# A fourth buffer of exponentials in the rotary table's room, and another order of the last tile's normalizations

## The diff under test

`NP` becomes 4. Step n with n % 4 = 3 writes its exponentials into `rgain`, read as bf16, and so the reload of the rotary table for the next tile waits for the last value product of the attention, and stands in SyncE's queue behind the copies of the `bg` and `pr` weights to DRAM. In the last tile VectorE makes the normalized blocks 0 and 1 and evicts their transposes right after the first two additions, ahead of the additions of blocks 2 and 3. TensorE transposes blocks 0 and 1, computes three (before: two) chunks of the gate and up products on their 256 columns, in PSUM banks 0 to 5, and then transposes blocks 2 and 3 (before: block 3 alone; block 2 stood ahead of the chunks).

```diff
--- before.py
+++ after.py
@@ -25,7 +25,7 @@
 SC_A = 0.125
 SC_M = 128.0 ** -0.5
 GROUPS = 68
-NP = 3
+NP = 4
 SOLO = 28
 MAGIC = 1597463007.0
 
@@ -200,7 +200,7 @@
         QO = sb("QO", [128, 4, TT], BF16)
         QmO = sb("QmO", [128, 4, TT], BF16)
         gmT = sb("gmT", [128, 4, TT], BF16)
-        mx = sb("mx", [128, NP, 1024], BF16)
+        mx = sb("mx", [128, 3, 1024], BF16)
         htok = sb("htok", [128, 4, D], BF16)
         junk = sb("junk", [128, D], BF16)
         fin = [sb(f"fin{i}", [128, 2, 512], F32) for i in range(2)]
@@ -240,6 +240,12 @@
                 fin[1][:, :, :].rearrange("p a n -> p (a n)")]
         sqb = [yb[:, 0:512], yb[:, 512:1024], AT[:, 20:22, :].rearrange("p a n -> p (a n)").bitcast(F32), sqq]
 
+        def prob(n):
+
+            if n % NP < 3:
+                return mx[:, n % NP, :]
+            return rgain[:, :, :].rearrange("p b n -> p (b n)").bitcast(BF16)
+
         def mkv(k):
             return QO[:, k, :] if k < 4 else QmO[:, k - 4, :]
 
@@ -361,7 +367,8 @@
                 if k0 == 0 and n0 == 0:
                     if j % 2 == 0:
                         loaded("wu" if up else "wg", 0 if t == 1 else t, j // 2)
-                    take(*ring_of(t), ("u" if up else "g", t, j), end)
+                    take(*(("E", [0, 1, 2, 3, 4, 5]) if t == NA + NB - 1 and j < 3 else ring_of(t)),
+                         ("u" if up else "g", t, j), end)
                 p = bank("u" if up else "g", t, j)
                 key = ("wu" if up else "wg", 0 if t == 1 else t, j // 2)
                 c = j % 2
@@ -522,7 +529,7 @@
                         i.then_inc(s["sc"], T.up("sc", tb, g, x))
                 if g:
                     for x, (h, kb) in enumerate(steps_of(g - 1)):
-                        n = step_no(tb, g - 1, x) % NP
+                        n = step_no(tb, g - 1, x)
                         if not kb:
                             o = 2 * h if kb is None else 2 * h + 1
                             if o and kb is None:
@@ -535,11 +542,11 @@
                             for o, w in ((6, Vm), (7, None)):
                                 for a in range(2):
                                     i = e.matmul(ps[:, o, :], lhsT=ones[:, :] if w is None else w[:, a, h * 128:(h + 1) * 128],
-                                                 rhs=mx[:, n, a * 512:(a + 1) * 512], start=(a == 0), stop=(a == 1))
+                                                 rhs=prob(n)[:, a * 512:(a + 1) * 512], start=(a == 0), stop=(a == 1))
                         else:
                             for a in range(2):
                                 i = e.matmul(ps[:, 6 + a, :], lhsT=V[:, kb, a * 64:a * 64 + 128],
-                                             rhs=mx[:, n, a * 512:(a + 1) * 512], start=(kb == 0), stop=(kb == 31))
+                                             rhs=prob(n)[:, a * 512:(a + 1) * 512], start=(kb == 0), stop=(kb == 31))
                         i.then_inc(s["pv"], T.up("pv", tb, g - 1, x))
 
             def gates(tb, q, k0, k1, ring, bufs):
@@ -656,17 +663,18 @@
                 merge(tb)
                 wo(tb)
             name, t = ("x2", NB - 1), NA + NB - 1
-            for b in range(3):
-                transposes(name, b, "T4", [4, 5, 6, 7])
+            for b in range(2):
+                transposes(name, b, "T4", [0, 1])
             e.wait_ge(s["hT"], T.at("hT", name, 1))
-            for j in range(2):
+            for j in range(3):
                 gate_up(t, j, 0, 8, False, ("silu", t, j), 0, 256)
                 gate_up(t, j, 0, 8, True, ("at", t, j), 0, 256)
-            transposes(name, 3, "T4", [4, 5, 6, 7])
+            for b in range(2, 4):
+                transposes(name, b, "T5", [6, 7])
             e.wait_ge(s["hT"], T.at("hT", name, 3))
             for j in range(NJ):
-                gate_up(t, j, 0, 8, False, ("silu", t, j), 256 if j < 2 else 0)
-                gate_up(t, j, 0, 8, True, ("at", t, j), 256 if j < 2 else 0)
+                gate_up(t, j, 0, 8, False, ("silu", t, j), 256 if j < 3 else 0)
+                gate_up(t, j, 0, 8, True, ("at", t, j), 256 if j < 3 else 0)
             for b in range(4):
                 down(t, b, 0, 44)
 
@@ -804,7 +812,7 @@
                         e.wait_ge(s["pv"], T.at("pv", *pv_of[n - NP]))
                     pv_of.append((tb, g, x))
                     b = slot["sc", tb, g, x]
-                    e.activation(out=mx[:, n % NP, :], in_=ps[:, b:b + 2, :].rearrange("p a n -> p (a n)"),
+                    e.activation(out=prob(n), in_=ps[:, b:b + 2, :].rearrange("p a n -> p (a n)"),
                                  func=AF.Exp, scale=SC_M if kb is None else SC_A).then_inc(s["ex"], T.up("ex", tb, g, x))
                 outputs(tb, g)
 
@@ -1390,14 +1398,17 @@
                 merge(tb)
                 for b in range(4):
                     add_wo(tb, b)
-                    if b in (2, 3):
+                    if tb < NB - 1 and b in (2, 3):
                         tok_x2(tb, b - 2)
+                    if tb == NB - 1 and b == 1:
+                        tok_x2(tb, 0)
+                        tok_x2(tb, 1)
+                        evict(("x2", tb), 0, hT, 16)
+                        evict(("x2", tb), 1, hT, 16)
             tb, t = NB - 1, NA + NB - 1
-            evict(("x2", tb), 0, hT, 16)
             tok_x2(tb, 2)
-            evict(("x2", tb), 1, hT, 16)
+            evict(("x2", tb), 2, hT, 16)
             tok_x2(tb, 3)
-            evict(("x2", tb), 2, hT, 16)
             evict(("x2", tb), 3, hT, 16)
             for j in range(NJ):
                 glu(t, j)
@@ -1437,7 +1448,7 @@
 
             def load_rope(kind, n, before):
                 if before is not None:
-                    ev = ("kvr", before[1], 1) if before[0] == "k" else ("qr", before[1], 3)
+                    ev = ("kvr", before[1], 1) if before[0] == "k" else ("pv", before[1], GROUPS - 1, 1)
                     e.wait_ge(s[ev[0]], T.at(*ev))
                 e.dma_start(out=rgain[:, :, :].rearrange("p b n -> p (b n)"), in_=rope[n]
                             ).then_inc(s["rope"], T.up("rope", kind, n, by=16))
@@ -1529,13 +1540,14 @@
                 if tb == 0:
                     for i in range(2):
                         keep("bg", i)
-                if tb + 1 < NB:
-                    load_rope("q", tb + 1, ("q", tb))
                 if tb == 0:
                     for i in range(2, 6):
                         keep("bg", i)
                     for i in range(6):
                         keep("pr", i)
+                if tb + 1 < NB:
+                    load_rope("q", tb + 1, ("pv", tb))
+                if tb == 0:
                     for i in range(2):
                         keep("wo", i)
                 if tb + 1 < NB:
```

## The program it belongs to

```python
h = rmsnorm(x, ffn1_pre[l])
x = x + 0.5 * rmsnorm(swiglu(h, ...), ffn1_post[l])
h = rmsnorm(x, mix_pre[l])
z = h @ w_in[l]
q, k, v, gu, gv, qm = jnp.split(z, splits, axis=-1)
q = apply_axial_rope(rmsnorm(q..., q_norm[l]), cos, sin)
k = apply_axial_rope(rmsnorm(k..., k_norm[l]), cos, sin)
br_attn = gqa_blocks(q, k, v) @ w_proj_attn[l]          # softmax(q k / 8) v, 4096 keys
br_gmlp = gmlp_spatial_gate(gelu(gu), gelu(gv), ...) @ w_proj_gmlp[l]
br_mem = memory_cross_attention(qm, km, vm) @ w_proj_mem[l]
gates = jax.nn.sigmoid(h @ w_branch_gate[l] + b_branch_gate[l])
merged = gates[:, :, 0] * br_attn + gates[:, :, 1] * br_gmlp + gates[:, :, 2] * br_mem
x = x + rmsnorm(merged @ w_out[l], mix_post[l])
h = rmsnorm(x, ffn2_pre[l])
x = x + 0.5 * rmsnorm(swiglu(h, ...), ffn2_post[l])
```

## The kernel as it stood

| | before |
| --- | --- |
| time, median of 3 | 2492.62 us (2486.9 to 2640.13) |
| the profiled execution | 2495.08 us |
| its span, slowest core (the others) | 2493.5 us (2469.7 to 2488.2) |
| granted TensorE clock of the cores | 0.984 to 0.991 |
| PE busy | 2319.9 us (93%) |
| ACT busy | 1037.5 us (42%) |
| DVE busy | 1033.8 us (41%) |
| chain that ended last | PE 82%, DVE 5%, DMA 5%, issue 4%, ACT 4% |

### Profiler output for the unedited kernel

The page is one execution under the profiler, slowest core; times in us unless marked ns, Lnnn a source line. Parts: engine busy times, 40 slices in busy tenths (PEclk is TensorE's granted clock), DMA queues, the critical chain, the costliest instruction groups (busy, mean ns, idle before and its releaser), DMA issues.

```text
span 2493.5 us, 35214 instructions; the slowest of 8 cores (2469.7 to 2493.5 us)
## 1 busy us (share of the span) xinstructions
PE 2319.9 (93%) x11328; PEld 1028.4 (41%) x11552; DVE 1033.8 (41%) x1779; ACT 1037.5 (42%) x1500; POOL 181.1 (7%) x342
## 2 busy tenths in 40 slices
PE   6999999999999999777788999998999989999898
PEld 2444545454545454332234333443333443333443
DVE  4114534352535342433157343456334573443512
ACT  2122223221222221368824677443776246774311
POOL 1110010101010100000000000000000100000010
PEclk9999999999999999999999999999999999999999
DMA  9874696969495848392176520466311655203471
GB/s 203 139 116 118 142 198 152 167 152 167 106 161 113 158 95 150 93 192 76 35 169 119 93 69 18 148 143 111 68 44 43 208 104 98 68 26 119 127 128 42
DMA packets 70590, 291.47 MB, mean 117 GB/s; under 512 B 7952, under 2 KB 8208, under 8 KB 62096
## 3 DMA queue, kind: packets, MB, share of 16 engines
q0 software_dynamic: 48096, 204.10, 44.8%
q1 hardware_dynamic: 22320, 85.10, 10.1%
HBM read 426.14 MB, written 32.51 MB: 184 GB/s over the span
## 4 chain that ended last, share of the span: by engine, by line
PE 82%; DVE 5%; DMA 5%; issue 4%; ACT 4%; DVEq 0%; ACTq 0%; SPq 0%; POOL 0%; POOLq 0%
PE ps L370 34%; PE ps L397 18%; PE ps L541 9%; PE ps L551 6%; PE ps L520 5%; DMA wun<-wu 2%; ACT mx L807 2%; PE ps L573 2%; PE ps L334 1%; PE ps L344 1%; PE ps L587 1%; PE ps L407 1%; PE ps L459 1%; DMA wun<-b_pr 1%; DMA xr<-xin 1%
## 5 line engine op out<-in xcount | busy, mean ns | idle before, releaser
L370 PE MATMUL ps<-hT,wun 128*128 128x512 bf16 (+1 forms) x3814 | 880.5, 382 | 25.7 <-DVE sg L1370 10.1
L807 ACT ACTIVATE mx<-ps 128x1024 bf16<-128x1024 f32 x528 | 513.6, 1022 | 155.3 <-PE ps L520 130.6
L370 PEld LDWEIGHTS ps<-hT,wun 128*128 128x128 bf16 x3904 | 383.4, 99 | 471.0 <-issue 42.5
L397 PE MATMUL ps<-wd,AT 128*128 128x512 bf16 x1893 | 432.2, 379 | 2.3
L731 ACT ACTIVATE sg<-ps 128x512 f32<-128x512 f32 x198 | 118.0, 596 | 553.0 <-PE ps L370 547.2
L397 PEld LDWEIGHTS ps<-wd,AT 128*128 128x128 bf16 x1936 | 188.9, 98 | 225.6
L973 DVE TENSOR_TENSOR AT<-sg,ps 128x512 bf16<-128x512 f32 x176 | 120.6, 687 | 387.5 <-PE ps L370 378.3
L541 PE MATMUL ps<-mx,V 128*128 128x512 bf16 x987 | 258.3, 381 | 8.7 <-issue 4.0
L520 PE MATMUL ps<-QO,KT 64*128 64x512 bf16 x1024 | 176.7, 382 | 39.2 <-ACT mx L807 37.2
L551 PE MATMUL ps<-hM,wun 128*128 128x512 bf16 x756 | 182.7, 384 | 18.1 <-ACT AT L862 12.1
L683 ACT ACTIVATE junk<-ps 128x1024 bf16<-128x1024 f32 (+1 forms) x76 | 67.6, 890 | 276.0 <-PE ps L397 209.1
(11 more groups left out here) (169 smaller groups left out, 1772.2 us busy)
## 6 DMA issues: line engine op xcount, KB each, us to landing
wun<-wg POOLq DMA_DIRECT2D x121, 512.0 KB, 7.2
wun<-wu POOLq DMA_DIRECT2D x121, 512.0 KB, 9.0
xr<-xin SPq DMA_DIRECT2D x64, 512.0 KB, 8.7
wun<-b_bg POOLq DMA_DIRECT2D x18, 1024.0 KB, 5.6
wun<-b_pr POOLq DMA_DIRECT2D x18, 512.0 KB, 5.7
x1s<-xr SPq DMA_DIRECT2D x16, 512.0 KB, 2.6
xr<-x1s SPq DMA_DIRECT2D x16, 512.0 KB, 9.0
out<-xr SPq DMA_DIRECT2D x16, 512.0 KB, 2.6
```

The source lines that it names most:

```text
L370: i = e.matmul(p[:, n0:n1], lhsT=weights(key, 8)[:, k, c * 128:(c + 1) * 128], rhs=src[:, k, n0:n1], start=(k == 0), stop=(k == 7))
L397: i = e.matmul(p, lhsT=act_t(t, j)[:, b * 128:(b + 1) * 128], rhs=wd[:, j, a * 512:(a + 1) * 512], start=(j == 0), stop=(j == NJ - 1))
L807: e.activation(out=mx[:, n % NP, :], in_=ps[:, b:b + 2, :].rearrange("p a n -> p (a n)"), func=AF.Exp, scale=SC_M if kb is None else SC_A) ...
```

## Expected

The prediction took TensorE to bound most of the kernel, with ScalarE pacing tile 0's attention. It summed 2492.6 - 13 (attention of tile 0) - 1 (tiles 1 to 3) - 3 (epilogue) = 2475.6 us, predicting 2476 us, range 2465 to 2489.

## Timing with the edit

New time over old: 0.9973, so close to no change.

| | before | after |
| --- | --- | --- |
| time, median of 8 runs each, on the same chip | 2489.31 us | 2481.93 us |
| ratio, 95% interval | | 0.9973 (0.9961 to 0.9986) |
| attention of tile 0, from the start of its first exponential to that of its last, mean of the 8 cores | 166.6 us | 158.2 us |
| from there to the first matmul of tile 0's output projection | 41.0 us | 41.1 us |
| from there to the start of the last output projection's last matmul (tiles 1 to 3) | 1053.5 us | 1052.8 us |

What follows compares the result with a forecast made beforehand.

Steps and rivals of the forecast that it cites:

- Where the gain would be: Attention of tile 0: the exception where ScalarE sets the pace; TensorE bounds most of the rest.
- In tiles 1 to 3, where it counted 1 us: Tiles 1 to 3: TensorE has enough other work, so only 1 us is counted as saved.
- The mechanism of the wait: Tile 0's attention: four buffers put the needed value product ahead of the scores, so exponentials' 17.3 us wait goes.
- how much of the wait becomes time: Tile 0's attention: forty waits of 0.36 us are 14.4 us, of which 13 us is taken as saved.
- part returns as a wait for scores: Tile 0's attention: behind a piece TensorE is later, so part returns as waits for scores, 8.6 us before the change.
- The epilogue: Last tile: half chunks start some 6 us earlier, full stream again about 2375.6; third chunk done by then gains 3 us.
- The reload of the table: Moved to a time when it is needed only a merge and a projection later; nothing counted for it.
- The strongest rival named: Merge weights: reload late or delaying them, TensorE stalls in three tiles, tile 0's gain lost; about 2502 us, no separate chance.

## Review

### Why the direction was right, and the gain less than half of the forecast

**The main cause.** The whole gain is the fourth buffer's, in the attention of tile 0. The stage went from 166.6 to 158.2 us, means of the 8 cores; with the buffers alone the kernel took 0.9974 of the time before (0.9962 to 0.9986) and the complete change took 0.9973 (0.9961 to 0.9986). With the new epilogue alone it took 0.9999 (0.9987 to 1.0011).

**Where the gain would be: right.** The prediction took tile 0's attention as the one stage that ScalarE paces. There 8.4 us came off. In tiles 1 to 3, where it counted 1 us, 0.7 us of 1053.5 came off, which is less than the cores differ among themselves.

**The mechanism of the wait: right.** The prediction said that with four buffers the value product that an exponential needs stands ahead of the scores in TensorE's order. The 17.3 us of such waits are gone. A run with another order confirms the cause from the other side: with score and value products alternating in TensorE's queue, three buffers have no such wait either, and the attention takes 151.6 us. The fourth buffer cured an order, not a lack of room.

**The step that failed: how much of the wait becomes time.** Of forty waits of 0.36 us, 14.4 us, the prediction took 13 us as saved (the trace has 17.3 us for the forty). It warned that part returns as a wait for scores, but left it nearly no room in the sum. It was half: ScalarE's waits for scores grew from 8.6 to 17.8 us, on the slowest core of each kernel. The forecast held a group without a piece to go from 2.30 us to the 1.94 us of its two exponentials. It overlooked that the next scores stand behind two value products in TensorE's queue: in the trace they start at 1197.65 us, 0.74 us after the exponential that runs meanwhile, and the next exponential waits 0.26 us for them; behind a piece it waits 0.75 us. With four buffers and one value product moved ahead of the second score the stage lost another 5.6 us (158.2 to 152.6 us). The exponentials' waits for scores gave 3.0 us of that (18.3 to 15.3 us, means of the cores), so the returned wait came in part from the order of the queue. What makes up the 15 us that stay was not tested.

**The epilogue: forecast 3 us, measured none.** The last stretch took 136.9 us before and after. The prediction held that the half chunks (gate and up products on the 256 columns of blocks 0 and 1) start some 6 us earlier, that the full stream starts no earlier, and that a third half chunk, half of 6.16 us, is done by then. The half chunks did start earlier, 4.2 us behind the projection's end and not 10.8, and the third was done. The stream started 1.6 us earlier, 17.0 and not 18.6 us behind the projection's end (means of the cores). Three things made the 3 us into nothing.

- The size of a half chunk, the term that was mis-sized. The 6.16 us for two was read from matmuls that ran mostly at half clock. 48 of them at full clock take 5.40 us, so one half chunk of 16 is worth 1.8 us.
- The clock. TensorE's granted clock has two levels here, 0.50 (1.2 GHz) and 1.00 (2.4 GHz). Before, the half clock covered most of the waits and of the half chunks. It cost time there, for the stream begins 13.1 us plus their duration behind the projection's end: 5.5 us on the mean of the cores, where 32 matmuls at full clock would take 3.6 us (two thirds of 5.40), so about 1.9 us. After, TensorE was busy 1.23 of the 5.5 us in front of the stream, and the stream's first 6 us ran at a mean of 0.58, which is 2.5 us lost (core 2). With 28 matmuls added in TensorE's waits, their products overwritten, the clock stayed at 1.00, and the stretch fell by just 2.5 us, to 134.4 us. So the new order did not bring the loss, it moved it from the half chunks to the stream and made it some 0.6 us larger. The Trainium skill says it as a rule, on the page "TensorE: Matmul & The Clock Gate", in Part 1: the array stands at half rate by default, and activity releases it. The trace agrees: 0.50 behind the waits, 1.00 in the stream.
- The banks. The three half chunks take their banks from a ring of their own, six turns fewer for the ring of four. So the last chunk of the stream ended in banks 0 and 1, which the first down projection takes, and TensorE waited 0.9 us there, on every core and never with the old epilogue. With the added matmuls kept and the down projections taking the other pair of banks first, the wait was gone and the stretch fell by another 1.1 us, to 133.2 us.

1.8 less 0.6 and less 1.1 leaves 0.1 us, and the mean of the cores shows 0.0. The 3.7 us between 136.9 and 133.2 us are not what the new order is worth: about 1.9 of them the old order would gain as well, were its clock held. The old epilogue with the clock held was not run. An estimate from the rows above puts it at 136.9 - 1.9 = 135.0 us, or a little less, as a transposition in front of its half chunks took 1.01 us where it takes 0.61 at full clock. Beside 133.2 us that makes the new order worth at most 1.8 us at a constant clock, the third half chunk, and not the 3 us forecast.

**The reload of the table: right.** It was said to cost nothing, though it now falls among the weights' loads. From the attention to tile 0's output projection the kernel takes 41.1 us (before 41.0). The strongest rival named, stalls behind a late table and about 2502 us, didn't happen.

**The sum.** The change was forecast to take 17 us off 2492.6 us and took about 6.7 us off. 8.4 us instead of 14 came from the attention, and 0 instead of 3 from the epilogue. The measured median, 2481.93 us, lies in the range given, beside 2489.31 us for the kernel before in the same comparison, 3.3 us under the figure that the forecast started from. The range was wide: it reached to 2489 us, so nearly no gain at all would have lain in it too, and that the median does says little about the sizes.

### What to carry to other kernels

A wait that another buffer removes is worth only its distance to the next wait in line: write down the engine's queue order behind the removed wait before taking it as saved, and see whether the order alone would remove it (here it did, and gave 15 us of 166.6 with the old three buffers). When work is moved in a stretch where TensorE mostly waits, ask which instructions run at the half clock before and after, and whether anything waits for them. In the changed kernel half chunks of 7.07 us let the stream start no later than half chunks of 5.40 us (16.6 to 16.9 and 16.7 to 17.1 us behind the projection), since VectorE's chain ended later. In the kernel before, where the chain ran through them, the half clock cost about 1.9 us, and at the head of the full stream 2.5 us. And size a piece of work at the clock at which it will run. Last, count the turns of a ring of buffers when some takes leave it: what shifts by two may meet the next user's first choice.

### What the runs showed of the hardware that was not expected

- The stretch with a changing clock varied from core to core of one execution (135.9 to 137.5 us before, 136.0 to 138.1 us after); with TensorE kept busy it was 134.3 to 134.4 us, and 133.2 to 133.3 us with the banks put right.
- In the changed kernel the half chunks, 48 matmuls of 256 columns, took 5.40 us on four cores of one execution, 7.07 us on three, core 2 among them (mean clock 0.76), and 8.15 us on core 6. The same instructions met the fall of the clock at different points.
- Exponentials of 128 x 1024 that follow one another without a wait overlap by some 0.1 us: one takes 1.02 us, two 1.94 and three 2.85. A wait of 0.36 us between two of them so costs about 0.46 us.
